# The last 192-column sum of a transformer layer's output on GpSimd instead of VectorE

## What was changed

The 192-column sum of batch 1 moves to the end of GpSimd's program, with a semaphore of its own; VectorE does the other sums. SyncE still issues the 192-column store first and the 64-column store second. The semaphores of two early tables, `ident_made` and `fold_made`, become one that counts to 2.

```diff
-        grid_set, ident_made, fold_made, rk_weighted = (sem(n) for n in ("grid_set", "ident_made", "fold_made", "rk_weighted"))
+        grid_set, tables_made, rk_weighted = (sem(n) for n in ("grid_set", "tables_made", "rk_weighted"))
...
-                pe.wait_ge(ident_made, 1)
+                pe.wait_ge(tables_made, 1)
...
-            pe.wait_ge(fold_made, 1)
+            pe.wait_ge(tables_made, 2)
...
+        out_by_gpsimd = sem("out_by_gpsimd")
...
-                sp.wait_ge(out_done, n + 1)
+                if (b, i) == (1, 0):
+                    sp.wait_ge(out_by_gpsimd, 1)
+                else:
+                    sp.wait_ge(out_done, b + 1)
                 sp.dma_start(out[:, b, cols], x2[:, b, cols]).then_inc(stored, 16)
...
+            pool.wait_ge(mul_done, pieces.index((1, 0)) + 1)
+            cols = PIECES[1][0]
+            pool.tensor_tensor(x2[:, 1, cols], x2[:, 1, cols], sig[1][:, cols], ALU.add).then_inc(out_by_gpsimd, 1)
...
-                    dve.wait_ge(mul_done, n)
-                    dve.tensor_tensor(x2[:, b, cols], x2[:, b, cols], sig[b][:, cols], ALU.add).then_inc(out_done, 1)
+                    if (b, i) != (1, 0):
+                        dve.wait_ge(mul_done, n)
+                        dve.tensor_tensor(x2[:, b, cols], x2[:, b, cols], sig[b][:, cols], ALU.add).then_inc(out_done, 1)
```

More of the change, by code:

```diff
@@ L800, in make_tables @@
                 chain.settle()
-                dve.tensor_scalar(ident[:, :], grid_f[:, :], float(P), None, ALU.is_equal).then_inc(ident_made, 1)
+                dve.tensor_scalar(ident[:, :], grid_f[:, :], float(P), None, ALU.is_equal).then_inc(tables_made, 1)
                 chain.step(dve.tensor_scalar(causal[:, :], grid_f[:, 0:OWN], float(OWN), None, ALU.is_ge))
@@ L805, in make_tables @@
                 chain.settle()
-                dve.tensor_scalar(fold[:, :], grid_f[:, :], 0.0, None, ALU.is_equal).then_inc(fold_made, 1)
+                dve.tensor_scalar(fold[:, :], grid_f[:, :], 0.0, None, ALU.is_equal).then_inc(tables_made, 1)
             dve.memset(masked[:, 0:2, :], 0.0).then_inc(zeros_set, 1)
```

## The computation

```python
x = x + mixed @ w_out
h = rmsnorm(x, g_ffn)
x = x + peer_ffn(h, peer_w_query, peer_sub_keys, peer_u, peer_v)
gate = sigmoid(rmsnorm(x, g_ple) @ w_ple_gate)
x = x + gate * (p @ w_ple_proj)
```

## Baseline

| what | us |
|---|---|
| time, median of 3 (lowest 318.92, highest 334.23) | 320.14 |
| the profiled execution's own time | 319.59 |
| its span, slowest core (core 6) | 317.6 |
| spans of the other cores | 314.4 to 316.4 |
| busy in the span: TensorE / VectorE / GpSimd / ScalarE | 204.8 / 193.2 / 88.4 / 78.4 |

### Profiler output for the unedited kernel

The page is one execution under the profiler, slowest core; times in us unless marked ns, Lnnn a source line. Parts: engine busy times, 40 slices in busy tenths (PEclk is TensorE's granted clock), DMA queues, the critical chain, the costliest instruction groups (busy, mean ns, idle before and its releaser), DMA issues.

```text
span 317.6 us, 4762 instructions; the slowest of 8 cores (314.4 to 317.6 us)
## 1 busy us (share of the span) xinstructions
PE 204.8 (64%) x1836; PEld 109.0 (34%) x1836; DVE 193.2 (61%) x533; ACT 78.4 (25%) x174; POOL 88.4 (28%) x78
## 2 busy tenths in 40 slices
PE   8999999999988950554216634055844424339965
PEld 3688876888545620111101411011400000003314
DVE  3567695710325888875988548877286465554552
ACT  3682318532112231101121212112511000000032
POOL 0000040400001672484305454034157363500000
PEclk9999999999999985555555755556755555557999
DMA  6999999999997999999999999999999999999940
GB/s 132 390 329 328 327 331 354 337 313 334 331 336 254 267 305 346 338 340 345 346 344 346 339 344 332 304 329 340 330 346 333 333 340 343 335 349 313 330 165 19
DMA packets 16150, 100.04 MB, mean 315 GB/s; under 512 B 2432, under 2 KB 3456, under 8 KB 4608
## 3 DMA queue, kind: packets, MB, share of 16 engines
q0 software_dynamic: 9504, 67.11, 62.8%
q1 hardware_dynamic: 6624, 32.63, 30.7%
HBM read 99.48 MB, written 0.26 MB: 314 GB/s over the span
## 4 chain that ended last, share of the span: by engine, by line
DMA 39%; DVE 12%; issue 5%; PE 5%; POOL 4%; ACT 2%; POOLq 1%; DVEq 0%; ACTq 0%
DMA w_raw<-uv,idx 28%; DMA w_raw<-uv,row_idx 11%; POOL w_raw L1015 2%; PE bank L264 2%; PE bank L1124 2%; DVE few_hit L1268 1%; POOL rows L1015 1%; DVE w_raw L1310 1%; DVE rows L1310 1%; ACT gelu L1193 1%; POOL w_raw L1022 1%; DVE diag L1318 1%; DVE top_i L1247 1%; POOLq L940 1%; PE bank L1060 1%
## 5 line engine op out<-in xcount | busy, mean ns | idle before, releaser
L1124 PE MATMUL bank<-w_raw,diag 128*32 128x256 f32 x352 | 43.4, 581 | 85.5 <-DVE diag L1318 85.1
L1015 POOL DMA_INDIRECT w_raw<-uv,idx x42 | 48.6, 1156 | 74.6 <-PE bank L1124 62.9
L1310 DVE SCALAR_TENSOR_TENSOR w_raw<-w_raw,h 128x1024 f32<-128x1024 f32 x44 | 53.7, 1222 | 22.6 <-DMA w_raw<-uv,idx 20.9
L1124 PEld LDWEIGHTS bank<-w_raw,diag 128*32 128x32 f32 x352 | 8.6, 133 | 117.3 <-DVE diag L1318 117.1
L1193 ACT ACTIVATE gelu<-dots 128x1 f32<-128x1 f32 x64 | 13.0, 203 | 128.1 <-DVE w_raw L1310 88.4
L1318 DVE TENSOR_SCALAR diag<-fold,gelu,gate 128x32 f32<-128x32 f32 x64 | 25.6, 399 | 24.0 <-ACT gelu L1193 23.9
L1124 PE MATMUL bank<-rows,diag 128*32 128x256 f32 x160 | 19.2, 569 | 18.3 <-DVE diag L1318 18.3
L1310 DVE SCALAR_TENSOR_TENSOR rows<-rows,h 128x1024 f32<-128x1024 f32 x20 | 24.5, 1224 | 10.3 <-DMA rows<-uv,idx 10.3
L1015 POOL DMA_INDIRECT rows<-uv,idx x20 | 25.1, 1255 | 19.7 <-PE bank L1124 17.2
L480 PE MATMUL bank<-w_hi,hT 128*128 128x512 f32 x64 | 17.9, 391 | 0.1
L216 PE MATMUL bank<-w_hi,hT 128*128 128x512 f32 (+1 forms) x48 | 17.2, 370 | 0.1
(11 more groups left out here) (216 smaller groups left out, 327.9 us busy)
## 6 DMA issues: line engine op xcount, KB each, us to landing
w_raw<-wts SPq DMA_DIRECT2D x19, 1024.0 KB, 20.1
over_tokens<-wts SPq DMA_DIRECT2D x4, 1024.0 KB, 16.6
over_hi<-wts SPq DMA_DIRECT2D x2, 1024.0 KB, 13.6
space<-xT_win SPq DMA_DIRECT2D x2, 512.0 KB, 6.6
w_raw<-wts SPq DMA_DIRECT2D x2, 512.0 KB, 8.7
space<-xT_win SPq DMA_DIRECT2D x1, 1024.0 KB, 11.5
kq<-wts SPq DMA_DIRECT2D x1, 1024.0 KB, 8.3
over_lo<-wts SPq DMA_DIRECT2D x1, 1024.0 KB, 19.4
```

Of the source, the lines that this page charges most:

```text
L1015: pool.indirect_dma_start(rows[j % ROWS], None, uv, bass.IndirectOffsetOnAxis(idx[:, j:j + 1], 0))\
L1124: last = pe.matmul(Y[b][quarter(q), 0:QW], diag[j % 4][:, :], rows[j % ROWS][:, at:at + QW], start=first, stop=last_step)
L1310: dve.scalar_tensor_tensor(out=u, in0=u, scalar=1.0, in1=h2[j // BATCH_STEPS][:, :], op0=ALU.mult, op1=ALU.mult, accum_out=dots[:, j:j + 1 ...
```

## A guess before measuring

The prediction took a short serial tail, from VectorE's last operations through the two stores to the last landing, to set the end. With 0 gained and 0.2 us lost it forecast 320.2 us, range 318.5 to 321.8.

## Measured

New time over old: 1.0093, so slower.

The changed kernel took 322.54 us (median of 8 runs, 321.54 to 329.0), the kernel before, timed beside it, 318.88. The ratio is 1.0093 with a 95% interval of 1.0068 to 1.0118: slower by about 3 us (0.0093 x 318.9; 2.2 to 3.8). The 329.0 and the 334.23 of before are disturbed executions, which the ratio leaves out.

A forecast was written before the change was run, and what follows sets the result against it.

The forecast's parts named there:

- The sum is 0 gained, 0.2 us lost: Serial tail at the kernel's end: VectorE's shed sum gains nothing, and the later first store costs 0.2 us.
- the second store is held both by VectorE's last sum and by the first store's issue: End of kernel: both holds end almost together near 315.6 us, so shortening one alone gains nothing.
- VectorE's last sum would end 0.36 us earlier: VectorE's tail: without the 192-column sum, its last sum ends near 315.25 us instead of 315.61.
- The first store 0.2 us late: SyncE's queue: the first store waits for GpSimd's sum and issues near 315.45 us instead of 315.25.
- the straight line through its longer operations: GpSimd's 192-column sum: about 0.53 us, from its 512-element (1228 ns) and 2048-element (4594 ns) operations.
- The rival that the two engines' sums hold each other up: Tail: VectorE's 64-column operations delay GpSimd's sum, one to four tenths us more, 320.8 us; slower by over 2%: 0.03.
- Wakes late after 40 idle microseconds: GpSimd's sum at the end starts late after idling: one to four tenths us more, 320.8 us; no separate chance.
- The range, 318.5 to 321.8: Whole kernel: forecast interval in us around 320.2, since executions scatter by more than the effect.
- within 2%: Whole kernel: changed time within 2% of the time before, chance 0.96; over 2% would need 6.4 us.
- The merged semaphore: Early in the kernel: it gates the same two events in the same order, so nothing was counted for it.

## Afterwards

### Why the prediction was wrong

**The main cause, which the prediction did not have.** The kernel became about 3 us slower because the drain that closes GpSimd's program costs 5.45 us when it begins late, behind all its 66 gathers, and the change moved it from a place where it was hidden to the very end. (The 66 are 32 rounds for each of the two batches, not 64 for each as the section on the kernel before has it, with the last two rounds in two gathers each.) Before, it stood right behind the last gather, its record began near 270 us of a 317.6 us span, and it was over 7 us before the end. With the addition behind a wait for VectorE's product it cannot begin until that wait is over, at 313.6 us, and together with the addition it takes 6.1 us, while the stores have landed at 316.2. Three runs show it. With the wait alone on GpSimd and all sums back on VectorE the kernel took 322.29 us, as slow as the changed one. With a second drain ahead of the wait, and the addition still on GpSimd, it took 319.63, against 319.45 for the kernel before. With GpSimd waiting for an event 6 us earlier, and all sums on VectorE, it took 319.44: the drain was as long, 5.45 us, but ended 3.0 us before it was needed.

**The step that failed** is "The sum is 0 gained, 0.2 us lost": the path that sets the end was taken to run through the two stores and to stop there. The profile's chain of waits and its busy times list no closing instruction, and the prediction took the landing of the last store for the end. The view of the block's closing line, in the trace before, shows GpSimd's drain as a 41 us instruction ending 7 us before the span and 3.0 us after the last gathered packet (310.7 against 307.7). So the trace already showed some microseconds of work behind the data, at the end of the engine to which an instruction was to be added.

**That the second store is held both by VectorE's last sum and by the first store's issue, so that shortening one gains nothing**: right. The second store's issue moved from 1.18 to 1.45 us after the start of the product because it stands behind the first. That VectorE's last sum would end 0.36 us earlier did not come: it ended 1.11 us after that start instead of 1.15.

**The first store 0.2 us late**: right in kind, measured 0.27 or 0.28. GpSimd's sum took 0.59 us instead of the 0.53 on the straight line through its longer operations, and it began 0.09 us after the product ended, not 0.05. With the drain paid early this is the whole price, 0.26 us from the product to the end.

**The rival that the two engines' sums hold each other up**: half right and without effect. It was VectorE that was clearly held: its 64-column sum, 0.22 us before, took 0.57, beginning 0.09 us after GpSimd's and ending 0.08 after it. GpSimd's sum began 0.06 us before VectorE's 64-column product ended, so a hold of that size may be in its 0.59 us; no run separates it. VectorE's sum ended at 314.33 us; the queue could not issue the second store before 314.67. The Trainium skill's page "SBUF — State Buffer", section "SBUF: two separate sides", says that a VectorE operation with two inputs in SBUF, the on-chip memory, and a GpSimd operation that reads SBUF exclude each other for the whole instruction, the first to start going first. The trace agrees: 0.57 us instead of 0.22 for VectorE's sum, and the two ends 0.08 us apart.

**"Wakes late after 40 idle microseconds"**: no; the addition began 0.09 us after the product's end, behind 38.7 idle us.

**The range, 318.5 to 321.8**, was built from the scatter of executions around a difference of 0.2 us. It missed because a whole term of 3.3 us was absent (6.74 - 3.40, from the product to the end with the late drain and with the early one), not because the scatter was misjudged. Its middle of 320.2 starts from a median of three, 320.14, which lies 1.3 us above the 318.88 timed beside the change; 320.14 and the 0.2 lost make 320.3. That the change stayed within 2%, as forecast, was luck: the absent term is 1% of this kernel's time, and nothing in the prediction bounded it. **The merged semaphore** shows no cost: it stands, too, in the kernel that took 319.44 us, against 319.45 before.

### What to carry to other kernels

Before giving an engine one more instruction near the end, look at what that engine does after it: the closing drain of GpSimd behind its gathers was work here, and a wait in front of it moved all of it. A drain placed behind the last gather, ahead of the late wait, paid early and hidden. When the span goes on after the last busy instruction and the last landing, read the closing line's own instructions, since neither busy time nor the chain of waits holds them.

### What the runs showed of the hardware

GpSimd's drain behind 66 indirect gathers took 5.45 us on every core of the two kernels in which GpSimd only waited, with the late wait and with the early one, to the nanosecond. With the late wait the last gathered packet had moved 8 us before it began (at 307.8 and 316.1 us, slowest core), with the early one 1.3 us (306.8 and 308.1), so it did not wait for data. In the block of engine programs ahead of the last, where GpSimd had issued no gather, its drain took 4.70 us around an operation of 4.59 (kernel before). Where a drain had been added right behind the last gather, the closing one took 0.70 us around an operation of 0.59. So in these two places, with no gathers left to settle, it cost about 0.1 us. Begun while gathers were in flight, the drain ended about 3.0 us after the last packet (310.7 against 307.7 us in the kernel before): some of its price seems to run beside the transfers. Both drains of 5.45 us also stood behind 34 to 40 us of an idle GpSimd. Its addition shows no such price, 0.59 us behind 38.7 idle us as behind the 4 us after the added drain. But a late drain without gathers was not tried, nor whether the 5.45 us grow with the number of gathers, nor what the drain does in them.
